# Sample rows as four column groups in PSUM quadrants, state products with full-height operands

### What does this kernel compute?

```python
# layer 0, spatial gating (a sample row is a chunk of one row)
u, v = split(gelu(h @ w_in), 2)            # 2048 columns each
v = layer_norm(v, ln_g, ln_b)
m = (u * (causal(w_s) @ v + b_s)) @ w_out  # (2048 -> 1024)
# layer 1, gated linear attention, 4 heads, d_k = 128, d_v = 256
q, k, v, g_out, r = split(h @ w_in)        # 512, 512, 1024, 1024, 16
log_a = log_sigmoid(r @ w_gate_up + b_gate) / 16
S = exp(log_a) * S + k^T v                 # per row and head, 128 x 256
o = rms_norm(q S) * silu(g_out); m = o @ w_out
# both layers
x = x + rms_norm(m); h = rms_norm(x)
x = x + rms_norm((silu(h @ w1) * (h @ w3)) @ w2)   # 1024 -> 2816 -> 1024
```

### What does the change do?

Where a product of the sample rows had 512 moving columns per matmul, `quads` now makes four matmuls per step of the contraction, each with a quarter of the output columns (256, or 128 for 512-wide results), whose outputs start at partitions 0, 32, 64 and 96 of one PSUM bank. This holds for the v half of the gating, both feed-forward outputs, the gating's output, K, V and the out-gate of the attention and its output projection, and also for the 16-column gate projection `r` of the prompt rows. The results are copied or activated quadrant by quadrant; `norm_out` first copies the four quadrants into `tmp`. The state product k^T v has 128 rows, 112 of them zero, in place of 16; the gate product has 128 rows (zero rows in `Wg`) in place of 17. The product q S is turned around: the state halves (128x128) are stationary and one column of q moves, so that the result stands transposed, and eight fp32 matmuls with the identity turn it back at the end; the masked copies of q (`Qm`) are gone. `by_two` no longer has the sample tile among the last tiles whose two halves are interleaved: it is put fifth, and the last three are prompt tiles.

```diff
--- before.py
+++ after.py
@@ -390,12 +390,12 @@
     eb = [alloc([128, HTOK], BF16) for _ in range(3)]
     Sst = alloc([128, 4, 256], F32)
     Sbf = alloc([128, 4, 256], BF16)
-    Wg = alloc([32, 512], BF16)
+    Wg = alloc([128, 512], BF16)
     Wr = alloc([128, 8, 16], BF16)
-    rT = [alloc([32, HTOK], BF16) for _ in range(2)]
+    rT = [alloc([128, HTOK], BF16) for _ in range(2)]
     rTs = alloc([32, NS], BF16)
     Ktok_s = alloc([NS, 512], BF16)
-    V_s = alloc([NS, D], BF16)
+    V_s = alloc([128, D], BF16)
     SG_s = alloc([NS, D], BF16)
     Lb_s = alloc([NS, 512], BF16)
     qS = alloc([128, 4, NS], BF16)
@@ -570,6 +569,11 @@
 
     def mm(out, pairs, prio=None, after=()):
         return mms([(out, pairs, True, True, False)], prio=prio, after=after)
+
+    def quads(b, nkc, n, lhs, rhs):
+
+        return mms([(PV(b, NS, n, 0, p0=32 * j), [(lhs(kc), rhs(kc, j))], kc == 0, kc == nkc - 1, False)
+                    for kc in range(nkc) for j in range(4)], slow=0.3)
 
     def transposes(items, np_, prio=None):
 
@@ -711,11 +716,17 @@
     def norm_out(T, mb, to=None):
         np_ = T.np_
         c = newstat()
-        act(small("junk", np_, 0, D), PV(mb, np_, D), AF.Square, scale=1.0 / 32, accum=c(0, np_))
+        tr_ = Res("tmp")
+        tm = part(tr_, np_, 0, D)
+        src = PV(mb, np_, D)
+        if T is stile:
+            src = tm
+            for j in range(4):
+                copy(part(tr_, np_, j * 256, (j + 1) * 256), PV(mb, np_, 256, 0, p0=32 * j))
+        act(small("junk", np_, 0, D), src, AF.Square, scale=1.0 / 32, accum=c(0, np_))
         ts(c(1, np_), c(0, np_), EPS, None, ALU.add)
         power(c(2, np_), c(1, np_), np_, 1)
-        tm = small("tmp", np_, 0, D)
-        stt(tm, PV(mb, np_, D), c(2, np_), gb[0:np_, :], ALU.mult, ALU.mult)
+        stt(tm, src, c(2, np_), gb[0:np_, :], ALU.mult, ALU.mult)
         if to is None:
             tt(T.x, T.x, tm, ALU.add)
         else:
@@ -731,8 +742,10 @@
     def by_two(ts_):
 
         last = 3 if filler[0] is None else 2
-        out = [(T, Res("ps", 2), (0, 1)) for T in ts_[:-last]]
-        tail = [(T, Res("ps", 2)) for T in ts_[-last:]]
+        out = [(T, Res("ps", 2), (0, 1)) for T in tiles[:-last]]
+        if stile in ts_:
+            out.insert(4, (stile, Res("ps"), (0, 1)))
+        tail = [(T, Res("ps", 2)) for T in tiles[-last:]]
         return out + [(T, b, (0,)) for T, b in tail] + [(T, b, (1,)) for T, b in tail]
 
     filler = [None]
@@ -780,18 +793,26 @@
     def gating(s):
         load_gb(0, 1)
         withs = s == 0
+        WV2 = []
         for nb in range(4):
             if s == 0:
                 gate = [powers[(0, 2, 5, 7)[nb]]] if nb else []
             else:
                 gate = [xl[-1]] if nb >= 3 else []
             W = slab("sg_w_in", 0, 0, 8, 2048 + 512 * nb, 512, gate)
+            WV2.append(W)
             for t in list(range(TPS)) + (["s"] if withs else []):
                 b = Res("ps")
                 if t == "s":
-                    mm(PV(b, NS, 512), [(hTs[:, kc, :], W[:, kc, :]) for kc in range(8)])
-                    act(vS[:, nb * 512:(nb + 1) * 512], PV(b, NS, 512), AF.Gelu)
-                    bn(NS, vS[:, nb * 512:(nb + 1) * 512], TPS, nb)
+                    if nb % 2 == 0:
+                        continue
+                    quads(b, 8, 256, lambda kc: hTs[:, kc, :],
+                          lambda kc, j: WV2[nb - 1 + j // 2][:, kc, j % 2 * 256:j % 2 * 256 + 256])
+                    for j in range(4):
+                        c0 = (nb - 1) * 512 + j * 256
+                        act(vS[:, c0:c0 + 256], PV(b, NS, 256, 0, p0=32 * j), AF.Gelu)
+                    for q in (nb - 1, nb):
+                        bn(NS, vS[:, q * 512:(q + 1) * 512], TPS, q)
                     if nb == 3:
                         layer_norm(NS, TPS, None,
                                    (sgvs, [vS[:, q * 512:(q + 1) * 512] for q in range(4)]))
@@ -847,7 +868,9 @@
             for nn in nns:
                 fill()
                 if T is stile:
-                    mm(PV(mb, NS, 512, nn * 512), [(gS[:, kc, :], W[kc // 8, nn][:, kc % 8, :]) for kc in range(16)])
+                    if nn == 0:
+                        quads(mb, 16, 256, lambda kc: gS[:, kc, :],
+                              lambda kc, j: W[kc // 8, j // 2][:, kc % 8, j % 2 * 256:j % 2 * 256 + 256])
                 else:
                     v = vg[T.name // 4]
                     mm(PV(mb, 128, 512, nn * 512), [(v[:, kc, colsof(T.name)], W[kc // 8, nn][:, kc % 8, :])
@@ -893,7 +916,9 @@
         for T, mb, nns in by_two(tiles + ([stile] if withs else [])):
             for nn in nns:
                 if T is stile:
-                    mm(PV(mb, NS, 512, nn * 512), [(gTfS[:, kc, :], W[kc // 8, nn][:, kc % 8, :]) for kc in range(NFF)])
+                    if nn == 0:
+                        quads(mb, NFF, 256, lambda kc: gTfS[:, kc, :],
+                              lambda kc, j: W[kc // 8, j // 2][:, kc % 8, j % 2 * 256:j % 2 * 256 + 256])
                 else:
                     g = gTf[T.name // 4]
                     mm(PV(mb, 128, 512, nn * 512), [(g[:, kc, colsof(T.name)], W[kc // 8, nn][:, kc % 8, :])
@@ -936,9 +961,12 @@
 
     def out_proj(T, W, src):
         np_ = T.np_
-        mb = Res("ps", 2)
-        for nn in range(2):
-            mm(PV(mb, np_, 512, nn * 512), [(src[:, kc, 0:np_], W[nn][:, kc, :]) for kc in range(8)])
+        mb = Res("ps", 1 if T is stile else 2)
+        if T is stile:
+            quads(mb, 8, 256, lambda kc: src[:, kc, :], lambda kc, j: W[j // 2][:, kc, j % 2 * 256:j % 2 * 256 + 256])
+        else:
+            for nn in range(2):
+                mm(PV(mb, np_, 512, nn * 512), [(src[:, kc, 0:np_], W[nn][:, kc, :]) for kc in range(8)])
         norm_out(T, mb)
         norm_in(T, 3)
 
@@ -964,20 +992,26 @@
                   True, False) for h in range(4)])
             act(qS[:].rearrange("p h j -> p (h j)"), PV(b, 128, 4 * NS), AF.Copy, scale=qscale)
             b = Res("ps")
-            mm(PV(b, NS, 512), [(hTs[:, kc, :], Wk[:, kc, :]) for kc in range(8)])
-            copy(Ktok_s[:, :], PV(b, NS, 512))
-            for j in range(2):
+            quads(b, 8, 128, lambda kc: hTs[:, kc, :], lambda kc, j: Wk[:, kc, j * 128:(j + 1) * 128])
+            for j in range(4):
+                copy(Ktok_s[:, j * 128:(j + 1) * 128], PV(b, NS, 128, 0, p0=32 * j))
+            memset(V_s[:], 0.0)
+            for Ws, dst in ((WV, V_s), (WG, SG_s)):
                 b = Res("ps")
-                mm(PV(b, NS, 512), [(hTs[:, kc, :], WV[j][:, kc, :]) for kc in range(8)])
-                copy(V_s[:, j * 512:(j + 1) * 512], PV(b, NS, 512))
-                b = Res("ps")
-                mm(PV(b, NS, 512), [(hTs[:, kc, :], WG[j][:, kc, :]) for kc in range(8)])
-                act(SG_s[:, j * 512:(j + 1) * 512], PV(b, NS, 512), AF.Silu)
+                quads(b, 8, 256, lambda kc: hTs[:, kc, :],
+                      lambda kc, j: Ws[j // 2][:, kc, j % 2 * 256:j % 2 * 256 + 256])
+                for j in range(4):
+                    if dst is V_s:
+                        copy(dst[0:NS, j * 256:(j + 1) * 256], PV(b, NS, 256, 0, p0=32 * j))
+                    else:
+                        act(dst[:, j * 256:(j + 1) * 256], PV(b, NS, 256, 0, p0=32 * j), AF.Silu)
         Sflat = Sst[:].rearrange("p h v -> p (h v)")
         for r in range(2):
             b = Res("ps")
-            mm(PV(b, 16, HTOK), [(Wr[:, kc, :], hT[:, kc, r * 512:(r + 1) * 512]) for kc in range(8)])
-            copy(rT[r][0:16, :], PV(b, 16, HTOK))
+            quads(b, 8, 128, lambda kc: Wr[:, kc, :],
+                  lambda kc, j: hT[:, kc, r * 512 + j * 128:r * 512 + (j + 1) * 128])
+            for j in range(4):
+                copy(rT[r][0:16, j * 128:(j + 1) * 128], PV(b, 16, 128, 0, p0=32 * j))
             for pr in range(2):
                 c0 = r * 512 + pr * 256
                 qb, kb = qTb[pr], kTb[pr]
@@ -995,7 +1029,7 @@
                 for t in (r * 4 + pr * 2, r * 4 + pr * 2 + 1):
                     qc = slice((t % 2) * 128, (t % 2) * 128 + 128)
                     b = Res("ps")
-                    mm(PV(b), [(rT[r][0:17, colsof(t)], Wg[0:17, :])])
+                    mm(PV(b), [(rT[r][:, colsof(t)], Wg[:, :])])
                     act(PV(b), PV(b), AF.Exp, scale=-1.0)
                     act(Lb[t % 2][:, :], PV(b), AF.Ln, bias=1.0)
                     b = Res("ps")
@@ -1042,17 +1076,12 @@
             out_proj(stile, WO, ogTS)
 
     def sample_states():
-        P.op(POOL, lambda e: e.memset(colmask[:], 0.0), [], [colmask[:]], 0.3)
-        P.op(POOL, lambda e: e.affine_select(out=colmask[:], in_=colmask[:], pattern=[[1, 16], [-1, 16]],
-                                             compare_op=ALU.not_equal, fill=1.0, base=0, channel_multiplier=0),
-             [colmask[:]], [colmask[:]], 0.5)
+        memset(Kmask[0][:], 0.0)
         b = Res("ps")
```

(29 more changed lines are left out.)

### What does the profiler show before the change?

The page is one execution under the profiler, slowest core; times in us unless marked ns, Lnnn a source line. Parts: engine busy times, 40 slices in busy tenths (PEclk is TensorE's granted clock), DMA queues, the critical chain, the costliest instruction groups (busy, mean ns, idle before and its releaser), DMA issues.

```text
span 1764.9 us, 27203 instructions; the slowest of 8 cores (1745.0 to 1764.9 us)
## 1 busy us (share of the span) xinstructions
PE 1697.6 (96%) x9719; PEld 833.9 (47%) x9719; DVE 702.2 (40%) x1182; ACT 619.6 (35%) x1081; POOL 236.7 (13%) x332
## 2 busy tenths in 40 slices
PE   4899999999999989999998999999999999999997
PEld 2345444444456644444443444444444555544443
DVE  3475441112346564222355645222243566521132
ACT  5342341112266652111344335222233667411111
POOL 3020110001121221001112011000111123100000
PEclk9999999999999999999999999999999999999999
DMA  8974165343190284537399355955807208445311
GB/s 163 154 108 75 24 108 73 48 73 60 21 135 1 33 130 75 87 60 137 85 197 166 74 83 90 183 109 127 152 22 108 49 1 133 83 72 82 51 51 47
DMA packets 144184, 155.74 MB, mean 88 GB/s; under 512 B 7394, under 2 KB 137044, under 8 KB 144052
## 3 DMA queue, kind: packets, MB, share of 16 engines
q0 software_dynamic: 116576, 111.47, 43.4%
q1 hardware_dynamic: 27476, 42.53, 8.1%
HBM read 246.89 MB, written 18.55 MB: 150 GB/s over the span
## 4 chain that ended last, share of the span: by engine, by line
PE 86%; DMA 9%; issue 2%; DVE 1%; POOL 1%; ACT 1%; DVEq 0%; SPq 0%; ACTq 0%; POOLq 0%
PE ps L567 84%; DMA t<-sg_w_in 5%; DMA t<-gla_w_in 3%; PE ps L581 2%; DMA t<-xp 1%; PE ps L565 1%; ACT t L509 1%; DVE t L520 1%; POOL t L543 1%; DVE t L535 0%; POOL t L589 0%; DMA yp<-t 0%; DVE t L528 0%; POOL t L661 0%; DVEq L1133 0%
## 5 line engine op out<-in xcount | busy, mean ns | idle before, releaser
L567 PE MATMUL ps<-t,t 128*128 128x512 bf16 (+7 forms) x8887 | 1655.6, 344 | 49.6 <-DMA t<-sg_w_in 18.7
L567 PEld LDWEIGHTS ps<-t,t 128*128 128x128 bf16 (+4 forms) x8887 | 782.5, 99 | 879.6 <-issue 107.0
L509 ACT ACTIVATE t<-ps 128x512 bf16<-128x512 f32 (+6 forms) x609 | 362.7, 608 | 843.9 <-PE ps L567 805.5
L520 DVE TENSOR_TENSOR t<-t,ps 128x512 bf16<-128x512 bf16 (+1 forms) x188 | 123.4, 658 | 447.0 <-PE ps L567 445.4
L535 DVE SCALAR_TENSOR_TENSOR t<-ps,t,t 128x512 bf16<-128x512 f32 (+5 forms) x216 | 167.0, 799 | 99.9 <-POOL t L543 62.8
L543 POOL TENSOR_TENSOR t<-t,t 128x1 f32<-128x1 f32 (+2 forms) x170 | 111.7, 659 | 639.4 <-DVE t L528 639.0
L509 ACT ACTIVATE t<-t 128x1024 bf16<-128x1024 f32 (+3 forms) x149 | 115.0, 772 | 215.0 <-DVE t L535 104.5
L520 DVE TENSOR_TENSOR t<-t,t 128x512 bf16<-128x512 bf16 (+8 forms) x212 | 159.7, 771 | 33.6 <-ACT t L509 26.2
L589 POOL DMA_DIRECT2D t<-ffn_w x72 | 63.4, 883 | 665.1 <-PE ps L567 618.2
L520 DVE TENSOR_TENSOR t<-ps,t 128x1024 bf16<-128x1024 bf16 (+2 forms) x84 | 90.0, 1076 | 141.9 <-PE ps L581 127.4
L509 ACT ACTIVATE t<-t,t 128x1024 bf16<-128x1024 f32 (+2 forms) x76 | 94.3, 1243 | 68.1 <-POOL t L543 66.7
(11 more groups left out here) (31 smaller groups left out, 102.7 us busy)
## 6 DMA issues: line engine op xcount, KB each, us to landing
t<-ffn_w POOLq DMA_DIRECT2D x56, 1024.0 KB, 11.1
t<-sg_w_in POOLq DMA_DIRECT2D x16, 1024.0 KB, 26.5
t<-gla_w_in POOLq DMA_DIRECT2D x12, 1024.0 KB, 16.5
t<-xp SPq DMA_DIRECT2D x16, 512.0 KB, 13.2
t<-sg_w_out POOLq DMA_DIRECT2D x8, 1024.0 KB, 15.8
t<-st_in SPq DMA_DIRECT2D x64, 128.0 KB, 3.8
yp<-t SPq DMA_DIRECT2D x16, 512.0 KB, 2.8
sts<-t SPq DMA_DIRECT2D x64, 128.0 KB, 4.5
```

Source lines behind the costliest of these rows:

```text
L509: return e.activation(out=rz(out), in_=rz(in_), func=func, scale=scale, **kw)
L520: return P.op(eng, lambda e: e.tensor_tensor(out=rz(out), in0=rz(a), in1=rz(b), op=op), [a, b], [out], cost, prio=prio)
L567: ins_ = e.matmul(o, rz(l), rz(r), start=a, stop=b)
```

### How long did it take before?

| | before |
|---|---|
| time, median of 3 runs | 1768.68 us (1763.11 to 1794.5) |
| the profiled execution | 1766.51 us, span 1764.9 us |
| spans of the 8 cores | 1745.0 to 1764.9 us |
| TensorE matmul (PE) | 1697.6 us busy, 96% |
| TensorE weight load (PEld) | 833.9 us, 47% |
| VectorE / ScalarE / GpSimd | 702.2 / 619.6 / 236.7 us |
| chain that ended last | PE 86%, DMA 9%, issue 2% |
| granted TensorE clock, mean | 0.99 |

### Faster or slower?

Change in run time: -3.7%.

The changed kernel takes 1703.68 us (median of 4 runs) against 1766.83 us, a ratio of 0.9626 with a 95% interval of 0.9561 to 0.9692: 63 us less. One of the four runs after was slow, 1907.66 us, with a lower granted clock on the cores of one die, and the ratio leaves it out. The forecast was 1731 us with a range from 1706 to 1758 us, so the direction was right and the gain almost twice the forecast one.

What follows compares the result with a forecast made beforehand. The prediction took TensorE to bound the kernel. Its terms, 23 (quarters less start) + 12 (states) + 2 (gate) - 2 (copies, transposes, zeroed operand) = 35 us from about 1766, gave 1731 us, range 1706 to 1758.

Steps and rivals of the forecast that it cites:

- What bounds the kernel: Whole kernel: TensorE, busy 1697.6 of 1764.9 us, so savings in its queue count almost in full, except the first 100 us.
- The quarters: Sample rows' 16-column matmuls: four quarters side by side cut 54.5 us to about 14; 27 us counted, 4 lost in the start.
- The third taken off: Sample rows' products: 560 weight loads at 80 to 100 ns may not all hide, so two thirds of 41 us counted.
- strongest way to no gain: Column groups share the weight-load path, exposed loads (50 us) eat the 41, state gap is a semaphore wait; about 1768 us.
- The loss in the start: First 100 us, where the matrix engine waits for loads: 4 us of the sample rows' gain lost.
- The state products: 64 state steps: excess of 10 to 22 us, removed in part by full-height operands, some given back to weight loads; 12 us.
- the fp32 transposes: Eight turning the state result back; with new copies and a zeroed operand they cost 2 us on the path.
- The gate product: Gate matmuls: a gain of 2 us.
- The tail: Kernel end, where the sample rows' last norm waits 2.88 us for a store: now ends with a full tile, about even.

### Why the gain was forecast too small

**The main cause of the 63 us: narrow matmuls cost TensorE's queue full price or more, and the change took most of that away in two ways. About 41 us came with the quarters of the sample rows' products, four of which run side by side, and the sample tile's new place (with the state and gate products put back as they were, the kernel took 1725.6 us, 0.977 of before). About 22 us came from the state and gate products (1703.7 against 1725.6), where TensorE no longer pays some 0.1 us at each change between a full stationary operand and a narrow one.**

**What bounds the kernel: right.** TensorE was busy 96% of the span before and after. On the mean of the cores its dense work (intervals between starts of up to 0.7 us) fell by 66 us and its waits (longer intervals) rose by 7, and the span of the profiled executions fell by 60; the time, which is that of the slowest core, fell by 63.

**The quarters, step mis-sized: 27 us forecast, less 4 in the start; about 41 measured.** The forecast had the right mechanism, four column groups side by side, and then took a third off because 560 weight loads might not hide. They hide: the quarters start 3 to 4 ns apart, a set of four takes 110 ns, which is the time of one quarter's 256 columns, and the busy time of these matmuls fell from 54.5 to 15.4 us, by 39 us, close to the full gain of 41 that the forecast had worked out first. The third taken off was the step that failed here. That it is the overlap, and not the narrower operand, the split results or the order of the tiles, shows when each quarter is run to its end before the next: the same matmuls then take 41.3 us and the kernel 1727.7; by the intervals they are still under 54.5 because one group overlaps with the next where it ends. The Trainium skill, "TensorE: Matmul & The Clock Gate", Part 3 on packing small matmuls, gives a spacing of about 4 ns per tile; the trace agrees with 3 to 4. The same part of the Trainium skill says that weight loads overlap matmuls in flight only when the row group differs; here all four groups use the same 128 rows, and 88 loads of 89 ns still pass in 2.29 us, so the measurement decides against that sentence. The forecast's strongest way to no gain, loads that stand exposed, thus did not happen.

**The loss in the start, 4 us forecast: right.** The waits between 60 and 120 us grew from 5.9 to 11.0 us on the mean of the cores, as the transfers set the pace there. Elsewhere the waits moved: 5.6 us between 560 and 660 us vanished, and 4.5 us came new between 120 and 560 us. Nearly all of this came with the quarters and the new order of the tiles: with them alone the waits in all were the same as before (40.2 against 39.7 us), with 9.7 us in the start and none between 560 and 660 us. Which of the two did it stays open, as the new place of the sample tile was never run by itself. The 7 us more that the waits come to in the end (47.1 us) appear only with the state and gate products, spread over several places.

**The state products, step mis-sized: 12 us forecast, 20 to 21 by the intervals.** The forecast saw the gap, put its excess at 10 to 22 us over the 64 steps, and counted on only a part, since the gap might be a wait on a semaphore, and since the two one-column matmuls would need weight loads of their own. Both doubts were wrong, and they are the step that failed here. The excess is a price of 94 to 100 ns for each change of the stationary operand's shape (full, 16 rows, 16 columns), and a step paid it three times: into the 16-row product (312 ns in place of 216), from it to the 16-column product (208 in place of 109), and back (209 in place of 109). With the state product alone put on 128 rows, the first excess vanished, the second stayed (203 ns), and the kernel gained 8 us, though the product waits for the same things. And the two one-column matmuls take 28 and 25 ns. In sum 64 x (96 + 99 + 209 - 53) ns = 22.5 us, less 1.9 for the fp32 transposes, which the forecast had at about that price. Alone, the padded rows give 64 x (96 + 5) ns = 6.5 us and the turned product, whose two matmuls then take 38 + 25 ns, 64 x 146 ns = 9.3, less 1.9: 13.9 together. Done both at once they give 20.6, because only then does a step pay for no change at all. The count of changes bears it out: 273 on a core before, 268 with the state and gate products put back, 46 after; 222 changes at 0.1 us are 22 of the 25 us by which the dense work of these two differs. The Trainium skill, "TensorEngine Tiling (Array Packing)", Key Properties, says that changing the tiling mode drains the engine, in distinction to changing the tile; the traces agree, with 94 to 100 ns for each change and 3 to 4 ns between column groups, if operands of 16 rows or 16 columns count as modes of their own, which no run here shows. Whether the 0.1 us is a drain, or the weight load that starts so late, was not tried.

**The gate product: 2 us forecast, 3 by the intervals.** Sixteen products with 17 rows had 317 ns in place of 216 and about 96 ns before them, 16 x 0.197 us; both excesses have gone.

**The tail: right.** From the start of the last matmul to the end it is 12.3 us before and 12.4 after: a norm still waits 2.9 us for the store that holds the one `tmp` buffer.

Added up, 39 for the quarters, 20.6 for the states and 3.2 for the gate make 63 of the 66 us of dense work. That this sum equals the fall of the time is luck, as the waits took 7 us back. Of the 3 us left, about 2.4 lie in intervals between full-size matmuls that are longer than the 216, 109, 56 and 25 ns of a steady stream; why they shrank is open.

**What one half does alone need not show in the time.** The turned product by itself cut dense work by 7 us and the time not at all (1.0001 of before, 0.999 to 1.0013): the scheduler's new order came with 6 us more of waits, most of them at the second attention, where the granted clock then dropped to 1.2 GHz on seven of eight cores.

### What carries over to other kernels?

Count in TensorE's queue not only the columns that stream, but the places where operands change between full and narrow, at about 0.1 us each here: a zero-padded operand of full height streams no column more and saves the change on each side whose neighbour is full. The whole gain comes only when all neighbours are full (8 us and nothing from either half alone, 22 from both with the gate products). A product with few stationary columns can be cut into four column groups with neighbouring matmuls in different groups, at close to a quarter of the time (54.5 us became 15.4). When a change passes through a scheduler, read dense work and waits apart, or a real saving can look like none.

### What was not expected of the hardware?

- A change between stationary operands of different shape (full, 16 or 17 rows, 16 columns) costs 94 to 100 ns, a little more than the narrow weight load of 85 to 91 ns. At a change the load starts 2 to 4 ns before its own matmul; between matmuls of one shape it starts 214 ns before (median), right behind the start of the one ahead.
- Column groups overlap even where the program puts them one after the other: by the intervals, some four matmuls ahead of a change of group the next group starts beside the old one (pairs 6 to 10 ns apart, then 99 to 104; 88 quarters in 8.4 us in place of 9.6).
- A matmul with one moving column is followed by the next after 25 to 28 ns (38 behind a narrow product), with a 128-column weight load each.
- Waits of some 4 us in all at one place were followed by 3.4 to 10.2 us at the lower granted clock, 1.2 GHz, on seven of eight cores; the eighth waited as long and kept 2.4 GHz.
